# A decoder layer on one core: three MLP down passes as 14 half-size products instead of 8 tiles, and the end of the gate stage in another order

**Trace summary.** One profiled execution on the slowest core, in us unless ns is written; L12 is line 12 of the kernel. 1 busy time (PEld: TensorE's weight loads), 2 busy tenths in 40 slices (PEclk: granted clock), 3 DMA queues, 4 the chain that ended last, 5 costly groups with the idle time before them and its releaser, 6 DMA issues.

```text
span 1230.4 us, 22310 instructions
## 1 busy us (share of the span) xinstructions
PE 1195.1 (97%) x9182; PEld 1130.6 (92%) x9182; DVE 741.8 (60%) x1265; ACT 510.1 (41%) x900; POOL 217.4 (18%) x221
## 2 busy tenths in 40 slices
PE   7999999999999999899999999999999999999995
PEld 6999999999889999899999997599999999999995
DVE  6777885577889978734345365346544544644634
ACT  5444445444555686422244135334322422422421
POOL 4000007454112476300020054011000000000000
PEclk9999999999999999999999999999999999999998
DMA  7323234334334876333336369322332332232221
GB/s 251 115 71 100 70 100 144 104 103 112 120 121 135 246 230 203 121 133 97 110 103 240 103 239 337 143 70 87 103 103 73 99 103 78 93 102 87 85 69 70
DMA packets 146087, 156.07 MB, mean 127 GB/s; under 512 B 6955, under 2 KB 135151, under 8 KB 145694
## 3 DMA queue, kind: packets, MB, share of 16 engines
q1 hardware_dynamic: 118864, 126.89, 31.6%
q10 hardware_dynamic: 24976, 17.22, 5.0%
q0 software_dynamic: 2160, 10.74, 2.4%
HBM read 138.74 MB, written 16.75 MB: 126 GB/s over the span
## 4 chain that ended last, share of the span: by engine, by line
PE 91%; DVE 5%; issue 1%; ACT 1%; DMA 1%; POOL 0%; SPq 0%; DVEq 0%; ACTq 0%
PE slot L422 45%; PE slot L440 10%; PE slot L442 5%; PE slot L441 5%; PE slot L439 5%; PE slot L443 5%; PE slot L2050 3%; PE aux L1845 2%; PE aux L1837 1%; PE aux L2110 1%; PE aux L1836 1%; DMA w_raw<-in_w_in 1%; PE slot L2158 1%; PE slot L1986 1%; DVE sring L1396 1%
## 5 line engine op out<-in xcount | busy, mean ns | idle before, releaser
L400 ACT ACTIVATE w_hi<-w_raw 128x1024 fp32r<-128x1024 f32 x186 | 197.0, 1059 | 476.7 <-PE slot L422 222.6
L407 DVE TENSOR_TENSOR w_lo<-w_raw,w_hi 128x1024 fp32r<-128x1024 f32 x159 | 197.3, 1241 | 286.0 <-ACT w_hi L400 283.6
L422 PE MATMUL slot<-a_hi,w_hi 128*128 128x260 f32 x1392 | 292.3, 291 | 0.0
L422 PE MATMUL slot<-a_hi,w_lo 128*128 128x260 f32 x1392 | 280.1, 283 | 0.0
L422 PE MATMUL slot<-a_lo,w_hi 128*128 128x260 f32 x1392 | 279.4, 282 | 0.0
L422 PEld LDWEIGHTS slot<-a_hi,w_hi 128*128 128x128 f32 x1392 | 215.6, 189 | 8.8 <-issue 8.3
L422 PEld LDWEIGHTS slot<-a_lo,w_hi 128*128 128x128 f32 x1392 | 214.2, 188 | 0.0
L422 PEld LDWEIGHTS slot<-a_hi,w_lo 128*128 128x128 f32 x1392 | 214.2, 188 | 0.0
L440 PE MATMUL slot<-c_two,w_hi 128*128 128x512 f32 x256 | 100.9, 394 | 0.0
L440 PE MATMUL slot<-b_two,w_hi 128*128 128x512 f32 x256 | 100.9, 394 | 0.0
L617 POOL TENSOR_TENSOR w_lo<-w_raw,w_hi 128x1024 fp32r<-128x1024 f32 x27 | 64.9, 2402 | 63.7 <-ACT w_hi L400 63.7
(11 more groups left out here) (401 smaller groups left out, 2256.0 us busy)
## 6 DMA issues: line engine op xcount, KB each, us to landing
w_raw<-in_w_in SPq DMA_DIRECT2D x32, 1024.0 KB, 5.9
w_raw<-in_w_up SPq DMA_DIRECT2D x16, 1024.0 KB, 5.4
w_raw<-in_w_down SPq DMA_DIRECT2D x16, 1024.0 KB, 5.1
sring<-in_state_ssm SPq DMA_DIRECT2D x16, 512.0 KB, 4.7
out_ssm_sample<-sring ACTq DMA_DIRECT2D x16, 512.0 KB, 5.1
w_raw<-in_w_ssd_proj SPq DMA_DIRECT2D x8, 1024.0 KB, 5.1
cache<-in_cache_mem_k SPq DMA_DIRECT2D x8, 1024.0 KB, 8.6
cache<-in_cache_mem_v SPq DMA_DIRECT2D x8, 1024.0 KB, 7.8
```

Of the source, the lines that this page charges most:

```text
L400: nc.scalar.activation(w_hi[:, t % 2], w_raw[:, t // 2 % 2, :, t % 2 * P:t % 2 * P + P], ACT.Copy).then_inc(hi_ready, 1)
L407: nc.vector.tensor_tensor(w_lo[:, t % 2], w_raw[:, t // 2 % 2, :, t % 2 * P:t % 2 * P + P], w_hi[:, t % 2].bitcast(F32), ALU.subtract).the ...
L422: last = nc.tensor.matmul(slot[t % 2][:, h, 0:HALF], w[:, t % 2, k, :], act[:, k, h * HALF:(h + 1) * HALF], start=(start and k == 0 and n ...
```

**Old kernel.**

| what | value |
|---|---|
| median of 3 runs | 1234.42 us (1233.12 to 1236.18) |
| profiled execution, own time / span | 1232.14 us / 1230.4 us |
| TensorE (PE) busy, of the span | 1195.1 us, 97% |
| VectorE (DVE) busy | 741.8 us, 60% |
| ScalarE (ACT) busy | 510.1 us, 41% |
| GpSimd (POOL) busy | 217.4 us, 18% |
| chain of work that ended last, by engine | PE 91%, DVE 5%, issue 1%, ACT 1%, DMA 1% |
| a w_up block, 1 MB: issue to landing, median | 5.4 us |
| high part of a weight tile on ScalarE, 128x1024 | 1.06 us |
| waits of TensorE for VectorE at the pooling branch's matmuls (L1986, gate_b) | 1.3 us in total |

**Task.**

```python
    hmid = rmsnorm(x, p['norm_mlp']) @ p['w_up']
    x = x + jnp.square(jax.nn.relu(hmid)) @ p['w_down']
```

```python
    out = jnp.einsum('blgc,gcd->blgd', d, pool_w.astype(jnp.float32)).reshape(b, L, POOL_WIDTH)
    ...
    yg = yg * lax.rsqrt(jnp.mean(yg * yg, axis=-1, keepdims=True) + EPS)
    ...
    merged = jax.nn.sigmoid(ga) * (ya @ p['w_ssd_proj']) + jax.nn.sigmoid(gb) * yb
```

**Change tried.** The down pass of the first three chunks is replaced. Hidden tiles 0 to 3 (upper) and 4 to 7 (lower) and the two token halves of 260 form a 2 x 2 block matrix, and each half of the 8 output tiles is a quad of 2 x 2 weight blocks. Seven products per quad (QUAD_STEPS, Winograd's form of Strassen's scheme) give the four output blocks; a product is 2 output tiles x 4 input blocks x 3 matmuls of 260 columns, 24 matmuls. VectorE forms the sums of weight blocks (S1 to S4) and of hidden blocks (kept, t4_raw), splits all of them, and adds each product's bank into x (read_bank, which in every step comes ahead of the step's weight sum and split; in the last two steps, ahead of the next up tiles' low weights). Weight parts of the products lie in a ring of four. All up tiles, and the fourth chunk's down tiles, go by the six-matmul form with separate high and low activations that the rest of the kernel uses. At the end of the gate stage the split of pooling weights' second tile and of the first projection tile moves from VectorE to GpSimd, and the sample tokens' norm is spread over later places.

```diff
-T_END = T_MLP + 16 * FF_CHUNKS
+CHUNK_STEPS = 22
+T_LAST = T_MLP + CHUNK_STEPS * (FF_CHUNKS - 1)
+T_END = T_LAST + 16
+UP_SPLIT = (0, 1, 2, 3, 4, 6, 8, 9)
+QUAD_SPLIT = (5, 7, 10, 11, 12, 13, 14, 15, 16, 17, 18, 19, 20, 21)
+QUAD_SUMS = {0: (0, "S4"), 2: (7, "S1"), 3: (7, "S2"), 5: (7, "S3"), 6: (7, "S4")}
+QUAD_STEPS = ("A11", "A12", "S2", "S3", "S1", "A22", "S4")
...
+        def quad_block(n, name=None):
+            name = name or QUAD_STEPS[n % 7]
+            if name in ("S1", "S2"):
+                return (sum1 if name == "S1" else sum2)[:]
+            row, half = {"A11": (0, 0), "A12": (0, 1), "A22": (1, 1), "A21": (1, 0), "S3": (1, 0), "S4": (0, 1)}[name]
+            raw = raw_quad if n < 7 else w_raw
+            return raw[:, :, 4 * half:4 * half + 4, row * P:(row + 1) * P]
+
+        def ring_slot(n, part):
+            k = (n + 2) % 4
+            return ((w_hi, w_hi2), (w_lo, w_lo2))[part][k // 2][:, k % 2]
+
+        def quad_bank(n):
+            q, j = n // 7, n % 7
+            if j == 1:
+                return slot[1]
+            if j in (3, 5):
+                return aux[:, 0:2, :]
+            return slot[0] if q == 0 else aux[:, 2:4, :]
...
+        def split_hi_quad(act, n, i):
+            if n == 0:
+                act.wait_ge(raw_quad_in, 32 + i * 32)
+            if n == 7:
+                act.wait_ge(raw_landed[1], 16 * 33 + i * 48)
+                act.wait_ge(raw_landed[0], 16 * 34 + i * 48)
+            if n % 7 in (2, 3, 6):
+                act.wait_ge(quad_sum, n // 7 * 4 + {2: 2, 3: 3, 6: 4}[n % 7] + i * 8)
+            nc.scalar.activation(two_units(ring_slot(n, 0)), quad_block(n), ACT.Copy).then_inc(hi_ready, 1)
+
+        def split_lo_quad(dve, n, i):
+            dve.wait_ge(hi_ready, T_MLP + QUAD_SPLIT[n] + 1 + i * CHUNK_STEPS)
+            nc.vector.tensor_tensor(two_units(ring_slot(n, 1)), quad_block(n), two_units(ring_slot(n, 0)).bitcast(F32),
+                                    ALU.subtract).then_inc(lo_ready, 1)
...
+            def load_up(u, c, freed, i=0):
+                m = (u + 1) % 2
+                sp.wait_ge(lo_ready, freed + i * CHUNK_STEPS)
+                sp.dma_start(w_raw[:, m], up[:, :, bass.ds(c * D + u * UW + i * D, UW)]).then_inc(raw_landed[m], 16)
+
+            def load_raw_quad(i):
+                for u in range(2):
+                    sp.dma_start(raw_quad[:, u], down[:, i, :, u * UW:(u + 1) * UW]).then_inc(raw_quad_in, 16)
+
+            def load_second_quad(i):
+                for u in range(2):
+                    sp.wait_ge(lo_ready, T_MLP + UP_SPLIT[5 + 2 * u] + 1 + i * CHUNK_STEPS)
+                    m = (u + 1) % 2
+                    sp.dma_start(w_raw[:, m], down[:, i, :, (2 + m) * UW:(3 + m) * UW]).then_inc(raw_landed[m], 16)
...
+            with sp.Fori(1, FF_CHUNKS - 1) as i:
+                sp.wait_ge(lo_ready, T_MLP - CHUNK_STEPS + 15 + i * CHUNK_STEPS)
+                load_raw_quad(i)
+                load_up(0, 0, T_MLP, i)
+                load_up(1, 0, T_MLP, i)
+                load_up(2, 0, T_MLP + 2, i)
+                load_up(3, 0, T_MLP + 4, i)
+                load_second_quad(i)
...
-                    for k in range(3):
+                    for k in range(4):
                         pool_lo_part(k)
                 elif n == 14:
-                    for k in range(3, 6):
+                    for k in range(4, KT):
                         pool_lo_part(k)
-            pool_lo_part(6)
-            pool_lo_part(7)
+            split_lo_pool(T_POOL + 1)
...
+            split_lo_pool(T_POOL + 2)
...
-                if k == 3:
+                if k == 1:
                     act.wait_ge(ys_ready, 1)
                     nc.scalar.activation(y_sq[:], y_s[:], ACT.Square).then_inc(ys_sq, 1)
+            split_hi(act, T_POOL + 2)
             act.wait_ge(ys_sum, 1)
             nc.scalar.activation(y_std[:], y_std[:], ACT.Sqrt, bias=eps_col[:, 0:1], scale=1.0 / (4 * GW)).then_inc(ys_std, 1)
-            split_hi(act, T_POOL + 2)
             act.wait_ge(ys_n, 1)
             nc.scalar.activation(a_hi[:, :, SEQ:TT], y_s[:, 0:8, :], ACT.Copy).then_inc(ys_hi, 1)
             act.wait_ge(pool_mm, 8)
...
+            def ff_up(k, i):
+                act.wait_ge(gemm_done, T_MLP + k + 1 + i * CHUNK_STEPS)
+                if k < 6:
+                    split_hi_up(act, k + 2, i)
+                else:
+                    split_hi_quad(act, k - 4, i)
+                if k in (2, 3):
+                    split_hi_quad(act, k - 2, i)
+                act.wait_ge(evacuated[k % 2], uses(T_MLP + k) + 2 + i * 4)
+                if k < 4:
+                    if k == 0:
+                        act.wait_ge(ff_lo, i * 16)
+                    nc.scalar.activation(kept[:, k, :], rt[k % 2][:], ACT.Square).then_inc(ff_sq, 1)
+                    act.wait_ge(ff_sq, k + 1 + i * 8)
+                    nc.scalar.activation(up_hi[:, k, 0:HALF], kept[:, k, 0:HALF], ACT.Copy).then_inc(ff_hi, 1)
+                    act.wait_ge(ff_t, k + 1 + i * 12)
+                    nc.scalar.activation(up_hi[:, k, HALF:TT], rt[k % 2][:, 0:HALF], ACT.Copy).then_inc(ff_hi, 1)
+                else:
+                    nc.scalar.activation(rt[k % 2][:], rt[k % 2][:], ACT.Square).then_inc(ff_sq, 1)
+                    act.wait_ge(ff_sq, k + 1 + i * 8)
+                    nc.scalar.activation(low_hi[:, k - 4, :], rt[k % 2][:], ACT.Copy).then_inc(ff_hi, 1)
+                    act.wait_ge(ff_t, 4 + 2 * (k - 4) + 1 + i * 12)
+                    nc.scalar.activation(t23_hi[:, k - 4, :], kept[:, k - 4, :], ACT.Copy).then_inc(ff_hi, 1)
+                    act.wait_ge(ff_t, 4 + 2 * (k - 4) + 2 + i * 12)
+                    nc.scalar.activation(t4_hi[:, k - 4, :], t4_raw[k % 2][:], ACT.Copy).then_inc(ff_hi, 1)
 
             with act.Fori(0, FF_CHUNKS - 1) as i:
                 for k in range(8):
-                    ff_up(T_MLP + k, k, k, i)
...
             nc.vector.tensor_tensor(y_s[:], y_s[:], zs[:, :, SEQ:TT], ALU.mult).then_inc(ys_ready, 1)
-            split_lo(dve, T_POOL + 1)
...
             pool_gated(0)
             y_lo(0, a_hi, a_lo)
             pool_gated(1)
-            dve.wait_ge(ys_mm, 1)
-            nc.vector.tensor_reduce(y_std[:], aux[:, 0, 0:P].rearrange("p (g k b) -> p g b k", g=GROUPS, b=NS), AX.X,
-                                    ALU.add).then_inc(ys_sum, 1)
             y_lo(2, a_hi, a_lo)
             pool_gated(2)
             y_lo(4, a_hi, a_lo)
             pool_gated(3)
+            dve.wait_ge(ys_mm, 1)
+            nc.vector.tensor_reduce(y_std[:], aux[:, 0, 0:P].rearrange("p (g k b) -> p g b k", g=GROUPS, b=NS), AX.X,
+                                    ALU.add).then_inc(ys_sum, 1)
             y_lo(6, a_hi, a_lo)
+            pool_gated(4)
             dve.wait_ge(ys_std, 1)
             chain(nc.vector.reciprocal(y_std[:], y_std[:]))
             chain(nc.vector.tensor_tensor(y_s[:], y_s[:], cols[:, C_SSD:C_SSD + 16].unsqueeze(2).to_broadcast([P, 16, NS]), ALU.mult))
             nc.vector.tensor_tensor(y_s[:].rearrange("p (g k) b -> p g k b", g=GROUPS), y_s[:].rearrange("p (g k) b -> p g k b", g=GROUPS),
                                     y_std[:].unsqueeze(2).to_broadcast([P, GROUPS, 4, NS]), ALU.mult).then_inc(ys_n, 1)
-            pool_gated(4)
-            split_lo(dve, T_POOL + 2)
             pool_gated(5)
             pool_gated(6)
             dve.wait_ge(ys_hi, 1)
             nc.vector.tensor_tensor(a_lo[:, :, SEQ:TT], y_s[:, 0:8, :], a_hi[:, :, SEQ:TT].bitcast(F32),
...
+            dve.wait_ge(lo_ready, T_POOL + 3)
             split_lo(dve, T_POOL + 3)
             for k in range(8):
                 if k not in Y_LO_POOL:
...
+            def relu_scaled(t, k, i=0):
+                dve.wait_ge(gemm_done, t + k + 1 + i * CHUNK_STEPS)
+                nc.vector.scalar_tensor_tensor(out=halves(rt[k % 2][:]), in0=in_slot(k % 2), scalar=0.0, in1=halves(rstd[:]),
+                                               op0=ALU.max, op1=ALU.mult).then_inc(evacuated[k % 2], 1)
...
+                out, in0, in1, op = {"S1": ("S1", "A21", "A22", ALU.add), "S2": ("S2", "S1", "A11", ALU.subtract),
+                                     "S3": ("S3", "A11", "A21", ALU.subtract), "S4": ("S4", "A12", "S2", ALU.subtract)}[name]
+                ins = nc.vector.tensor_tensor(quad_block(n, out), quad_block(n, in0), quad_block(n, in1), op)
+                ins.then_inc(quad_sum, 1)
+                dve.wait_ge(quad_sum, n // 7 * 4 + int(name[1]) + i * 8)
...
+            def ff_up(k, i):
+                relu_scaled(T_MLP, k, i)
+                if k < 6:
+                    split_lo_up(dve, T_MLP + UP_SPLIT[k + 2], k + 2, i)
+                else:
+                    split_lo_quad(dve, k - 4, i)
+                dve.wait_ge(ff_sq, k + 1 + i * 8)
+                if k < 4:
+                    nc.vector.tensor_tensor(rt[k % 2][:, 0:HALF], kept[:, k, HALF:TT], kept[:, k, 0:HALF], ALU.subtract).then_inc(ff_t, 1)
```

(225 more changed lines are left out.)

40 lines of the change are left out of this document (22 added, 18 removed).

**Forecast.** TensorE was taken to bound the MLP, busy for all 362.00 us; 1234.4 - 14.3 (columns) - 0.4 (tail) - 0.5 (gate end) + 7 (new waits) = 1226 us, 8 times in 10 between 1219 and 1233 us.

**Effect.** The edit saved 1.2% of the run time.

The changed kernel takes 1219.55 us (median of four runs, 1219.09 to 1220.11), the kernel before 1233.77 us beside it: a ratio of 0.9882, 95% interval 0.9865 to 0.9899, so 14.2 us less. The forecast was 1226 us, 8 times in 10 between 1219 and 1233 us.

What follows compares the result with a forecast made beforehand.

Steps and rivals of the forecast that it cites:

- The prices: MLP on TensorE: 2.88 us for a product of 24 matmuls, 5.77 us for a six-matmul tile, 5.72 us for a present tile.
- 14.3 us for columns: MLP on TensorE: 366.1 us now, 351.8 us after, with 40 tiles and 42 products, so 14.3 us less.
- the new form of the up tiles: MLP up passes: a six-matmul tile takes 5.77 us, against 5.72 us for a tile of the present form.
- the term for new waits: Start of each product down pass: TensorE waits on VectorE 2 to 3 us per chunk, some 7 us in all.
- The other wait foreseen, at product 2: Start of the down pass: product 2 wants bank 0 read at 5.8 us, with VectorE running late.
- The case that the prediction feared most: Next up block's load: if landing takes 10 us, 3 us per chunk join 4 us of VectorE waits, giving 1240 us.
- The new order at the end of the gate stage: End of the gate stage, reordered: worth little, taken as 0.5 us gained.

**Why the prediction was right, and which term of it was too large.**

**What made the kernel faster is that TensorE has fewer columns to stream where it alone sets the time.** In three chunks the down pass became 14 products of 2.88 us in place of 8 tiles of 5.72 us. By the trace a chunk fell from 91.52 to 87.04 us, 4.5 us each, 13.4 us in three; the fourth chunk, whose tiles have six matmuls for each 128 input channels in place of five and are slightly slower, gives back 0.7 us by the tile prices. From the first matmul of the MLP to the last of the kernel the traces have 372.64 us before (843.78 to 1216.42) and 359.69 us after (843.67 to 1203.36), 12.95 us less, and the two spans differ by 13.0 us. With the MLP part alone, the gate stage's end in its old order, the kernel took 1221.27 us against 1233.67 us, 12.4 us of the whole gain of 14.2 us.

**The prices were right.** The prediction took 2.88 us for a product and 5.77 us for an up tile of the new form; measured were 2.88 and 5.765 us. Its 14.3 us for columns compare with 13.4 us from three chunks less 0.7 us in the fourth, plus the 1.8 us of waits that the three contain: 14.5 us. That the new form of the up tiles costs rather than gains was right too: the kernel before, with only the form of its MLP tiles changed, became 2.0 us slower (1235.65 us), where the two tile prices say 3 us.

**The step that failed is the term for new waits: about 7 us forecast, 1.8 us measured.** The prediction let VectorE come out of the last up step about 6 us after that step's tile had ended on TensorE, while the second product of the down pass (product 1) needs that tile's low part after about 4 us, and it allowed 2 to 3 us of waits a chunk there and in the next products. The trace shows two things that made the wait smaller. What product 1 needs isn't the end of the step but the sixth of its eight instructions, and that was finished 4.39 us after the tile's end (896.19 against 891.80 us). The step was shorter too: VectorE was through after 5.27 us (897.07 us), because the eight instructions, 5.00 us by their durations, overlap in the records, and because only one of them waited for ScalarE, 0.39 us, where the forecast of 6 us leaves about 1 us. So product 1 lost 0.60 us a chunk, the same in all three.

The other wait foreseen, at product 2, did not come, and that was close. Product 2 needs VectorE to have read the PSUM bank of product 0, after 5.8 us by the prediction; the read ended after 5.96 us (897.76 us). It was in time only because the wait at product 1 had put off product 2 to 898.16 us. Behind it came no wait of weight, since a product needs only the read of the product two before it. With 1.8 us for 7 the sum would have been 1221 us. The measured 1219.55 us lies only 0.5 us inside the lower end of the predicted range, 1219 to 1233 us, and of the 6.5 us by which the forecast was too high this one term is 5.2 us.

**So the term was mis-sized, not invented.** VectorE did need all of the time there. With the same instructions in another order, VectorE's read of each product's bank behind the step's weight sum and split instead of ahead of them, the bank of product 0 was read 2.5 us later (900.22 us), the down passes grew from 41 to 45 and 47 us, and the kernel took 1233.91 us: the whole gain was gone, with no column added. The early reads are a condition of the gain.

**The case that the prediction feared most did not come about, by a small margin.** It was a time of 1240 us, if the next chunk's up weights, which can be loaded only after VectorE's last split of the products' weights, took 10 us to land. They were asked for at 924 us, 8.8 us before their use at 932.78 us (the prediction had 11.5 us), the two loads had a median of 6.5 us to landing, and TensorE did not wait. In the timelines of ScalarE and VectorE the first up tile's high and low parts are made in this time:

```profile
929.39 2.01 ACT L457 ACTIVATE w_hi<-w_raw 128x1024 fp32r<-128x1024 f32 x2 [6.85 <-DMA w_raw<-in_w_up]
...
931.00 1.23 DVE L461 TENSOR_TENSOR w_lo<-w_raw,w_hi 128x1024 fp32r<-128x1024 f32 x1
```

The low part was ready at 932.23 us, 0.55 us before TensorE began on the tile.

**The new order at the end of the gate stage was worth little, as forecast:** alone it gave 1.3 us (ratio 0.9989, interval 0.998 to 0.9999) where 0.5 us was taken. Its mechanism isn't isolated: the trace shows one wait removed there (2.3 us, ahead of the matmul that sums the sample tokens' squares) and another grown (for gate_b, the gated result of the pooling branch, from 1.3 to 2.9 us), and the stage from the first pooling matmul to the projection's second tile lasts 23.4 us in both profiles.

**What to carry to other kernels.**

An algorithm with fewer multiplications pays on a saturated TensorE only as long as the engine that forms its sums keeps every hand-over inside the distance that the buffers allow; compare the moment at which each bank is read with the start of the product that wants it, not busy shares. Put what releases the next matmul ahead of what prepares a later one: here that order alone was worth 14 us. When VectorE runs without waits, price a chain of its instructions by starts, not by the sum of durations, and TensorE's waits also by starts, since the listed idle time runs short.

**What the runs showed of the hardware that was not expected.**

**A wait of 2 us can cost nearly as much again in the granted clock, or nothing.** In the kernel that reads each product's bank only after the step's weight sum and split, the first chunk's product behind a listed wait of 2.02 us took 4.45 us, with 0.57 granted between 900 and 904 us; in the second and the third chunk the product behind a listed wait of 2.05 us took 2.98 us (993.52 to 996.50, 1085.00 to 1087.98), at full clock. In the changed kernel the same happened at the end of the gate stage, after a wait of 1.97 us for gate_b that ended at 505.25 us. Windows of the changed kernel, the granted clock third from the end:

```profile
504.00:506.00 2.00, 0.75 (x6) 0.75 (x7) 1.94 (x4) 0.26 (x1) 0.45 (x1) 1.00 0.00 0
506.00:508.00 2.00, 1.70 (x9) 1.42 (x8) 0.38 (x1) 0.23 (x1) 0.00 (x0) 0.51 0.00 0
508.00:510.00 2.00, 2.00 (x12) 2.00 (x13) 2.00 (x4) 2.00 (x4) 0.00 (x0) 0.64 0.00 0
```

Half of full clock is the lower of the two levels, 1.2 of 2.4 GHz. From 496 to 510 us the traces of five kernels of this case have a mean of 0.88, with the old gate order as with the new; that of the kernel before has 1.00. From the first pooling matmul to the second tile of the projection, the old order took 23.42 us in the kernel before (491.19 to 514.61) and 24.14 and 23.83 us in the two other kernels that have it, in which the clock fell; the new order took 23.37 to 23.40 us in its three kernels, though the clock fell in all of them. So the profile of the kernel before, which kept its clock, hides what the new order gives this stage, by these single profiles some 0.4 to 0.8 us at a clock that fell. What decides whether the clock falls stays open. The Trainium skill, page "TensorE: Matmul & The Clock Gate", Part 1, says that the level follows how busy the engine has lately been; the traces agree (1.00 while matmuls ran back to back, 0.51 and 0.57 after a gap), but show also gaps of the same length without a drop.

**A small VectorE instruction took eight times its usual time beside a GpSimd split.** Timeline of the changed kernel, end of the gate stage: a 128x128 multiplication of y_s, alone and beside GpSimd's weight split.

```profile
492.05 0.29 DVE L1579 TENSOR_TENSOR y_s<-y_s,zs 128x128 f32<-128x128 f32 x1
...
502.03 2.41 POOL L704 TENSOR_TENSOR w_lo<-w_raw,w_hi 128x1024 fp32r<-128x1024 f32 x1
502.26 2.34 DVE L1609 TENSOR_TENSOR y_s<-y_s,y_std 128x128 f32<-128x128 f32 x1
```

Its counterpart before, with GpSimd idle, took 0.29 us at 504.09 us. It starts after the split and ends just behind it (504.60 against 504.44 us), and gate_b, for which TensorE then waited 1.97 us, came next on VectorE. The Trainium skill, page "SBUF — State Buffer", section "Who interferes with whom", says that a VectorE instruction with two inputs in SBUF contends with a GpSimd instruction that reads SBUF; this row agrees, 2.34 us against 0.29. The three kernels with the new gate order all show 2.34 us for this instruction and 2.9 us of waits for gate_b, the three with the old order 0.29 us and at most 1.3 us. No run moved this split alone, so that the pair caused the longer wait is read from the timelines.
